# A two-layer encoder trunk in one launch: weight ring of 11 slots instead of 8, and a retention mixer that works on rows not yet divided by their root mean square

## The edit

1. **Ring of 11 slots.** All buffers are laid over one region by hand. Slots 8 to 10 hold attention's and retention's arrays when they hold no expert units, so `x`, the attention heads' arrays, the retention tables, the gain of the retention mixer and of the second expert norm, and the arrays of values and gates lie in ring slots. The order of slots per layer is a table (`MOE_SLOTS`). Layer 0 loads unit 3 after the scores of head 7, unit 4 after the last weighting, 5 to 7 after the first half of the output projection, 8 to 10 after all of it. Layer 1 loads units 0 to 2 ahead of retention unit 4, 3 to 9 as retention frees slots, 10 after the second expert norm has read its gain.
2. **Loads that SP takes over.** The gain of the retention mixer and `consts_odd` are issued by SP behind the first four retention units. The constants' masks are a transfer of their own, behind the attention weights. POOL loads the second gain after `mix0`.
3. **Retention on unscaled rows.** `xn` for `mix1` is rows times gain, without the root mean square r. ACT takes the squares after it has drained the transposes. Values are scaled by r squared, gates by r, and the head norm's sum and factor by r squared and r.
4. **First weight split ahead of the norm.** ACT splits retention unit 0 ahead of the norm's work, DVE two of its four pieces.
5. **`xn` in plain order.** DVE reads and writes in order; PE's stationary operand in transposes and gathers takes every eighth float (`every_eighth`).
6. **Loops over groups and over retention's two trips are written out.** The counts for the number of rounds are two matmuls ahead of the ranks; `sel` for the first group is built ahead of the wait for the number of rounds, for a later group during the group before. `xg` has one buffer.

```diff
-RING = 8
+RING = 11
...
-            return 5 + j % 2, 1 + j % 4
+            return ODD_HIGH[j % 2], ODD_RAW[j % 4]      # ODD_RAW, ODD_HIGH = (0, 6, 4, 1), (2, 3)
...
+        MOE_SLOTS = ((1, 2, 3, 8, 10, 9, 5, 7, 0, 6, 4), (8, 5, 7, 0, 6, 4, 2, 1, 3, 10, 9))
...
@@ sync: layer 0, then retention
-            sp.dma_start(const[:, :], consts).then_inc(const_in, 16)
+            sp.dma_start(const[:, :], consts[:, 0:NFIXED]).then_inc(const_in, 16)
...
+            sp.dma_start(masks[:, :], consts[:, NFIXED:]).then_inc(masks_in, 16)
...
-                sp.wait_ge(even_used, idx + 2 if idx < 3 else EVEN_UNITS)
-                load_expert_part(0, 0, idx)
+                if u < 3:
+                    sp.wait_ge(even_used, u + 2)
+                elif u == 3:
+                    sp.wait_ge(pe_s, PE.at("S7"))
+                elif u == 4:
+                    sp.wait_ge(pe_s, PE.at("O15"))
+                else:
+                    sp.wait_ge(even_used, 6 if u < 8 else EVEN_UNITS)
+                load_expert_part(0, u)
...
             for j in range(4):
-                sp.wait_ge(moe_used[0], n0 * (GROUPS * BODY_UNITS) + (j + 1))
+                moe0_left(odd_parts(j)[1])
                 load_odd(0, j)
+            moe0_left(9)
+            sp.dma_start(gain_o[:, :], ln_mix_o[0:1, :].broadcast_to([P, D])).then_inc(gain_in[0], 16)
+            sp.dma_start(odd[:, :], consts_odd).then_inc(odd_in, 16)
+            for u in range(3):
+                moe0_left(moe_slot(1, u))
+                load_expert_part(1, u)
...
+            for u, used in zip(range(3, RING - 1), (13, 14, 15, 15, 16, 16, 16)):
+                sp.wait_ge(odd_used, 2 + used)
+                load_expert_part(1, u)
+            sp.wait_ge(dve_s, V.at("ffn1:xn1"))
+            load_expert_part(1, RING - 1)
@@ gpsimd
-            pool.dma_start(gain[:, 1, :], bcast(ln_ffn[0:1, :], D)).then_inc(gain_in[1], 16)
...
-            pool.dma_start(gain[:, 0, :], bcast(ln_mix_o[0:1, :], D)).then_inc(gain_in[0], 16)
+            pool.dma_start(gain_e[:, :], bcast(ln_ffn[0:1, :], D)).then_inc(gain_in[1], 16)
...
-            pool.dma_start(gain[:, 1, :], bcast(ln_ffn[1:2, :], D)).then_inc(gain_in[1], 16)
-            pool.dma_start(odd, consts_odd).then_inc(odd_in, 16)
@@ tensor
+            def every_eighth(v, k):
+                return v.rearrange("p (a b) -> p b a", b=DC)[:, k, :]
...
+                nc.tensor.matmul(wk[2][:, 0:32], all_ones, a_[0], start=True, stop=False)
+                nc.tensor.matmul(wk[2][:, 0:32], all_ones, a_[1], start=False, stop=True).then_inc(pe_s, PE.done(f"ct{l}"))
...
-                    with pe.Fori(0, GROUPS) as i:
+                    for i in range(GROUPS):
...
-                                                b[:, k * P:(k + 1) * P], xn[:, c, 4 * half + k, :],
+                                                b[:, k * P:(k + 1) * P], every_eighth(xn[:, c, :], 4 * half + k),
...
-            pe.wait_ge(dve_s, V.at("mix1:xl3"))
+            pe.wait_ge(dve_s, V.at("mix1:xl2"))
             pe.sem_inc(odd_used, 2)
-            with pe.Fori(0, RH // 2) as i:
+            for i in range(RH // 2):
@@ scalar
-            norm_stats("mix1", summed)
+            odd_high_of(0, 0)
+            high_xT("mix1")
+            preload(ACT.Sqrt)
+            act.wait_ge(dve_s, V.at("mix1:xn1"))
+            summed(1)
+            for c in range(TC):
+                root_mean("mix1", c, yr[:, :, :].rearrange("p c n -> p (c n)"))
+                act.wait_ge(act_s, A.at(f"mix1:sa{c}"))
+            nc.scalar.activation(std, ss, ACT.Sqrt, scale=1.0 / D, bias=eps[:, 0:1]
+                                 ).then_inc(act_s, A.done("mix1:std"))
             preload(ACT.Silu)
-            high_xT("mix1")
             for b in range(4):
                 act.sem_inc(odd_drained[b], 1)
...
-                        ins = nc.scalar.activation(vr[:, c, :], b[:, :], ACT.Copy)
+                        act.wait_ge(dve_s, V.at("mix1:rs"))
+                        ins = nc.scalar.activation(vr[:, c, :], b[:, :], ACT.Copy, scale=row_r2[:, c:c + 1])
@@ vector
-                        stt(xn[:, c, :, :], by_eight(src), rstd[:, c:c + 1], by_eight(gain[:, slot, :]),
+                        stt(xn[:, c, :], src, rstd[:, c:c + 1], gain[:, :],
...
+                choose(0)
                 dve.wait_ge(rounds_set[l], 1)
...
-            norm("mix1", summed, 0, gain_in[0])
+            odd_low_of(0, 0, 0)
+            odd_low_of(0, 0, 1)
+            dve.wait_ge(gain_in[0], 16)
+            for c in range(TC):
+                summed(c)
+                tt(xn[:, c, :], total[:, c, :], gain_o[:, :], ALU.mult).then_inc(dve_s, V.done(f"mix1:xn{c}"))
             low_xT("mix1")
+            odd_low_of(0, 0, 2)
+            odd_low_of(0, 0, 3)
...
-                    ts(ms, ss, 1.0 / RV, EPS, ALU.mult, ALU.add).then_inc(O["ms_done"], 1)
+                    link(tt(ms, ss, row_r2, ALU.mult))
+                    ts(ms, ms, 1.0 / RV, EPS, ALU.mult, ALU.add).then_inc(O["ms_done"], 1)
```

More of the change, by code:

```diff
@@ L136, in build, with at @@
         base = (nc.sbuf_base + 31) // 32 * 32
-        ring = sb("ring", [P, RING, UNIT])
-        x = sb("x", [P, TC, D])
-        xn = sb("xn", [P, TC, DC, P])
-        xnT = sb("xnT", [P, DC, SEQ])
-        gain = sb("gain", [P, 2, D])
-        arena = sb("arena", [P, NARENA])
-        const = sb("const", [P, NCONST])
+        AT_A = RING * UNIT
+        NA = 4696
+        AT_XN = AT_A + NA
+        AT_CONST = AT_XN + TC * D
+        AT_SMALL = AT_CONST + 384
+        whole = sb("whole", [P, AT_SMALL + 1008])
         pick = sb("pick", [P, HEADS], F32R)
-        small = sb("small", [P, 1008])
         rounds = sb("rounds", [1, 2], I32)
+        def at(floats, name, shape, dt=F32):
+            return nc.alloc_sbuf_tensor_at(name, shape, dt, offset=base + 4 * floats)[tuple(slice(None) for _ in shape)]
+        ring = at(0, "ring", [P, RING, UNIT])
+        xn = at(AT_XN, "xn", [P, TC, D])
+        const = at(AT_CONST, "const", [P, NFIXED])
+        small = at(AT_SMALL, "small", [P, 1008])
         def C(name, rows=P):
@@ L159, in __call__ @@
                 return a.rearrange(pattern, **dims) if pattern else a
-        def over(name, shape, floats):
-            return nc.alloc_sbuf_tensor_at(name, shape, F32R, offset=base + 4 * floats)
-        AT_FORGET = 2 * TC * 512 + 2 * HEADS * SEQ + 2 * 4 * SEQ
-        AT_X = RING * UNIT
-        AT_XN, AT_XNT, AT_ARENA = AT_X + TC * D, AT_X + 2 * TC * D, AT_X + 3 * TC * D + 2 * D
-        part = [over(f"slot{s}_parts", [P, UNIT], s * UNIT) for s in range(RING)]
-        exh = over("even_x_high", [P, DC, SEQ], 5 * UNIT)
@@ L173, in build @@
[L173 to L181 removed]
+        part = [at(s * UNIT, f"slot{s}_parts", [P, UNIT], F32R) for s in range(RING)]
@@ L898, in keep_running @@
                     for _ in range(n):
-                        nc.tensor.matmul(wk[3][:, :], ident, x[:, 0, 0:512], start=True, stop=True)
+                        nc.tensor.matmul(wk[3][:, :], ident, small[:, 0:512], start=True, stop=True)
                 keep_running(3)
@@ L1310, in experts @@
                 with act.Fori(0, nr) as r:
-                    with act.Fori(0, GROUPS) as i:
+                    for i in range(GROUPS):
                         it = r * GROUPS + i
@@ L1407, in _ @@
             preload(ACT.Sqrt)
-            summed = experts(1, lambda c: act.wait_ge(O[f"out{c}"], RH))
+            _, summed = experts(1, lambda c: act.wait_ge(O[f"out{c}"], RH))
+            preload(ACT.Sqrt)
             norm_stats("fin", summed)
@@ L1574, in _ @@
                 if a < 8:
-                    ins = tt(pr, sc[:, 0:384], C("mla"), ALU.add)
+                    ins = tt(pr, sc[:, 0:384], masks[:, 0:384], ALU.add)
                 else:
@@ L1721, in _ @@
             sinT = odd[:, 256:512][:, None, :].broadcast_to([P, 2, SEQ])
-            with dve.Fori(0, RH // 2) as i:
+            for i in range(RH // 2):
                 def got(name, hp):
```

362 lines of the change are left out of this document (182 added, 180 removed).

## The program it belongs to

```python
for layer in range(2):
    mixer = even_mixer if layer == 0 else odd_mixer
    x = x + mixer(rmsnorm(x, ln_mix), ...)
    x = x + hier_moe(rmsnorm(x, ln_ffn[layer]), ...)
return rmsnorm(x, ln_f)

def odd_mixer(h, w_in, w_out):          # retention, RET_QK = 256, RET_V = 512, 4 heads
    q, k, v, g = split(h @ w_in)
    q = rope(q); k = rope(k) * RET_QK ** -0.5
    o = _rms(retention(q, k, v))        # root mean square over the 512 values of a head
    return (o * silu(g)) @ w_out

def hier_moe(h, ...):                   # 32 experts: gate and up 1024x512, down 512x1024, float32
    ...                                 # group = argmax of 4, experts = top 2 of its 8
    hid = silu(xb @ w_gate[e]) * (xb @ w_up[e])
    return hid @ w_down[e]
```

## Where the time went without the edit

| what | value |
|---|---|
| median of 3 runs | 1361.05 us (1360.0 to 1364.25) |
| profiled execution, its own time | 1359.65 us |
| its span, first to last instruction | 1357.8 us |
| busy share PE, DVE, ACT, POOL | 73%, 25%, 20%, 3% |
| moved | 458.45 MB, mean 338 GB/s |
| instructions | 28880 |

### Its profile

How to read it: one execution, slowest core, us unless ns; L and a number is a source line. 1 busy time by engine, 2 the same in 40 slices (tenths; PEclk the granted TensorE clock), 3 DMA queues, 4 the chain that set the end, 5 groups by cost and what they waited for, 6 DMA issues and landing times.

```text
span 1357.8 us, 28880 instructions
## 1 busy us (share of the span) xinstructions
PE 989.8 (73%) x12800; PEld 730.3 (54%) x12800; DVE 337.2 (25%) x697; ACT 272.4 (20%) x545; POOL 40.2 (3%) x71
## 2 busy tenths in 40 slices
PE   5977997757757576665699999988576666656665
PEld 3954665435544354553588788765354444444443
DVE  3355331111111111111545445431110111111111
ACT  3544230000000000000443543521000000000001
POOL 2013200000000000000000000000000000000000
PEclk8985799988787887988799999998787878979878
DMA  9630059999999999999836645489999999999994
GB/s 326 246 125 0 1 222 428 426 426 426 428 426 425 426 427 426 425 427 426 315 125 220 245 154 185 153 336 426 427 426 427 427 425 427 426 427 426 427 426 197
DMA packets 55173, 458.45 MB, mean 338 GB/s; under 512 B 4960, under 2 KB 14240, under 8 KB 30352
## 3 DMA queue, kind: packets, MB, share of 16 engines
q1 hardware_dynamic: 53936, 452.96, 80.8%
q0 software_dynamic: 1120, 3.68, 0.9%
HBM read 455.58 MB, written 1.05 MB: 336 GB/s over the span
## 4 chain that ended last, share of the span: by engine, by line
DMA 58%; PE 34%; DVE 4%; issue 1%; POOL 1%; ACT 1%; DVEq 0%; SPq 0%; PEldq 0%; POOLq 0%; ACTq 0%
DMA ring<-in_w_down 22%; DMA ring<-in_w_gate 18%; DMA ring<-in_w_up 16%; PE wk L962 5%; PE wk L645 4%; PE wk L649 4%; PE wk L648 4%; PE wk L987 3%; PE wk L632 2%; PE total L645 2%; PE total L649 2%; PE total L648 2%; DMA ring<-in_w_in_e 1%; POOL xn L582 1%; PE wk L946 1%
## 5 line engine op out<-in xcount | busy, mean ns | idle before, releaser
L962 PE MATMUL wk<-ring,arena 128*32 128x128 f32 x8192 | 302.1, 310 | 166.1 <-DMA ring<-in_w_up 87.3
L962 PEld LDWEIGHTS wk<-ring,arena 128*32 128x32 f32 x8192 | 259.7, 125 | 216.6 <-DMA ring<-in_w_up 99.8
L987 PE MATMUL wk<-ring,arena 128*32 128x256 f32 x2048 | 167.1, 481 | 117.6 <-DMA ring<-in_w_down 94.8
L987 PEld LDWEIGHTS wk<-ring,arena 128*32 128x32 f32 x2048 | 74.3, 132 | 194.2 <-issue 175.1
L1695 DVE TENSOR_TENSOR arena<-wk,arena 128x128 f32<-128x128 f32 x64 | 24.0, 375 | 444.2 <-ACT arena L1323 444.2
L1323 ACT ACTIVATE arena<-wk 128x128 f32<-128x128 f32 x64 | 17.8, 278 | 460.2 <-PE wk L962 460.2
L1706 DVE COPY arena<-wk 32x256 f32<-32x256 f32 x128 | 54.3, 424 | 221.2 <-PE wk L987 220.4
L1330 ACT ACTIVATE arena<-wk 32x256 f32<-32x256 f32 x128 | 47.8, 373 | 297.5 <-PE wk L987 296.8
L1462 DVE TENSOR_TENSOR slot_parts<-ring,slot_parts 128x1024 fp32r<-128x1024 f32 (+1 forms) x78 | 97.2, 1302 | 32.4 <-ACT slot_parts L1154 31.0
L1154 ACT ACTIVATE slot_parts<-ring 128x1024 fp32r<-128x1024 f32 (+1 forms) x78 | 81.8, 1114 | 51.7 <-PE wk L645 34.4
L946 PEld LDWEIGHTS wk<-arena,xn 128*128 128x128 f32 x512 | 67.2, 216 | 33.7 <-issue 33.7
(11 more groups left out here) (278 smaller groups left out, 1026.3 us busy)
## 6 DMA issues: line engine op xcount, KB each, us to landing
ring<-in_w_gate SPq DMA_DIRECT2D x64, 2048.0 KB, 35.1
ring<-in_w_up SPq DMA_DIRECT2D x64, 2048.0 KB, 36.1
ring<-in_w_down SPq DMA_DIRECT2D x64, 2048.0 KB, 36.0
ring<-in_w_in_o SPq DMA_DIRECT2D x8, 2048.0 KB, 9.0
ring<-in_w_in_o SPq DMA_DIRECT2D x8, 1024.0 KB, 11.8
ring<-in_w_out_o SPq DMA_DIRECT2D x4, 2048.0 KB, 7.8
ring<-in_w_in_e SPq DMA_DIRECT2D x3, 2048.0 KB, 18.3
ring<-in_w_out_e SPq DMA_DIRECT2D x2, 2048.0 KB, 12.6
```

The lines of the kernel that those rows point to most:

```text
L962: last = nc.tensor.matmul(wk[0][32 * j:32 * j + 32, part * P:(part + 1) * P], xe[:, k, :], w_[:, k, j * P:(j + 1) * P], start=(k == 0), st ...
L987: last = nc.tensor.matmul(wk[3][32 * j:32 * j + 32, 0:256], hidT[:, k, :], wd[:, k, j * 256:(j + 1) * 256], start=(k == 0), stop=(k == 3))
```

## Timing with the edit

Run time went down by 1.5%.

The changed kernel takes 1341.18 us (median, 1339.7 to 1342.38); the kernel before took 1361.76 beside it. The ratio is 0.9847, with a 95% interval of 0.9828 to 0.9866. The profiled execution has a span of 1339.4 us, 18.4 less than before. The forecast was 1340.0 us.

What follows compares the result with a forecast made beforehand. Transfers were taken to bound the experts, PE or chains of small steps the rest. Terms of -21.9 - 15.2 - 2.0 - 0.4 + 19.5 - 0.8 = -20.8 us gave 1340 us; range 1322 to 1352, the forecast's own case 1334 to 1349.

Steps and rivals of the forecast that it cites:

- What bounds: Experts: transfers set the pace; from unit 11's landing to layer 0's last, 84 units take 418.7 us, 4.98 each.
- Ring: Start of each layer's experts: unit 11 lands sooner, -21.9 us in layer 0 and -15.2 us in layer 1.
- Start: Before attention: masks and a gain no longer compete with attention's first weights; -2.0 us, bounds 0 to -2.8.
- Routers: Both routers: savings on DVE, counts and selection against PE's stepped weight loads; -0.2 us a layer, -0.4 in all.
- The upper bound of the working: Routers: stepped weight loads double the 0.12 us of each of 40 passes, +4.8 us a layer; +1.8 was taken.
- Retention's start: Between layer 0's experts and retention: DVE waits for the late gain, so PE starts later; +19.5 us, bounds +18 to +21.
- Rival (a): Retention's start: small transfers pass the queue, so the gain isn't late; +4.0 instead of +19.5 us, 1325 us; chance 0.14.
- Inside retention: Within retention: one trip back, 0.78 us on the chain, goes; -0.8 us.
- Sum: Whole kernel: all terms together give -20.8 us, from 1359.65 to 1338.9 us, a median of 1340 us.
- (b): Experts: written-out loops double the hitches from instruction loading, 14 us come back, 1354 us; chance 0.10.
- (c): Routers and retention's start: stepped weight loads at four times the cost over 96 passes make it slower, 1370 us; chance 0.05.
- (d): Experts: the ring gives nothing as transfers are hidden anyway, only the loss stays, 1377 us; chance 0.01.

Runs made afterwards that it cites:

- e2: Changed kernel with its 11 slots but never more than 8 units ahead, units 3 to 7 of layer 0 waiting for attention's end; 1376.21 us, ratio 1.0098.
- e3: Changed kernel with the two expert norms' rows regrouped: DVE reads with a step, PE's transposes and gathers read in order; 1341.73 us, ratio 0.9842.
- e1: Changed kernel with SP issuing the retention mixer's gain ahead of the first retention unit, into a free row buffer; 1331.66 us, ratio 0.9766.
- b1: Kernel before with SP issuing the retention gain behind the first four retention units, and the last gain behind layer 1's experts; 1380.02 us, ratio 1.0122.
- the changed kernel's second run: The changed kernel timed again with nothing edited, in a later group of runs; 1345.23 us, ratio 0.9873 to the kernel before.
- e5: Changed kernel with the signal freeing four banks for retention's first products given before the squares, root and table load; 1339.81 us, ratio 0.9834.
- c1: Changed kernel with the edits of e1, e5 and e3 together; 1324.42 us, ratio 0.9715.
- c2: Changed kernel with the edits of c1, and the matmuls that only keep PE busy ahead of the gather left out; 1324.12 us, ratio 0.9711.

## Review

### Why the prediction was right, point by point

**What bounds** held: from unit 11's landing to T there are 419.8 us (predicted 418.7, as before), and the landing of one early unit sets the end of a layer.

**Ring.** Rightly worked out. From the first use of a unit to the landing of unit 11, layer 0 took 236.16 - 205.99 = 30.17 us and now 7.8: -22.4 (predicted -21.9). Layer 1 took 23.5 and now 7.4: -16.1 (-15.2). Unit 4 left at 168.18, as read from the earlier trace rows. e2 shows that no other part of the change gives this; how much of it is slots and how much the earlier issue was not run.

**Start.** Attention ends at 182.97 instead of 183.97, -1.0 where -2.0 was taken; inside the bounds. No run tested it alone, and first landings of the same code lay 2.6 us apart.

**Routers: the step that failed.** Predicted -0.2 a layer. From attention's end to the first use it was 205.99 - 183.97 = 22.02 and is 24.35, **+2.3**; in layer 1, from 878.61 to 900.40 and from 875.63 to 899.06, **+1.6**. In all +4.0 instead of -0.4. These 4.4 us are more than the 2.4 by which the forecast missed the span (-18.4 for -20.8): the other terms together came out 2 us better than forecast and hid part of it. The term that was mis-sized is the stepped weight load: 40 passes at 0.046 were taken, from VectorE's 1.4 times. e3 shows it for the 32 gather passes: 0.233 us instead of 0.112, twice, +3.9 at the full clock. For the transposes it is near nothing: eight on the chain took 1.16 us and 1.09 in e3. The upper bound of the working, a doubling, was the right value for four fifths of the passes, and VectorE was the wrong neighbour: its ratio of 1.4 did not carry over to this engine. The Trainium skill (SBUF — State Buffer, Door 1: The DMA port swizzle) has the rule that each access to a new 16-byte line pays. For the gather the measurement agrees with its direction; for the transposes, which read the same rows by the same step, it hardly does. A second thing was overlooked: the filler stood in the kernel before too, and in layer 0 it ended only 0.16 us ahead of the gather, so an earlier selection could win little there.

```profile
196.21 3.66 PE L899 MATMUL wk<-x,const 128*128 128x512 f32 x4
200.03 0.48 PE L946 MATMUL wk<-arena,xn 128*128 128x128 f32 x2 [0.16 <-DVE arena L1675]
```

From the last rank product to the gather the chain went from 3.64 us to 3.14 in layer 0, where the filler ran at the lower clock, and from 3.39 to 1.80 in layer 1, where it ran at the full one.

**Retention's start.** Right in mechanism and size. The gain landed at T + 25.7 (predicted 25.4), PE began at T + 35.2 (36.2): +18.5 against +19.5. e1 and b1 show it from both sides, -13.6 and +16.5 us. That the size agrees within 1 us is partly luck: in the changed kernel's second run the gain landed at T + 23.9 and PE began at T + 33.4, +16.7. Rival (a), that the gain isn't late, is out. In this part one stall was seen but not named as avoidable: the signal behind the squares and the root, 3.4 us (e5).

**Inside retention.** 671.62 to 878.61 was 206.99, 670.09 to 875.63 is 205.54: -1.45 (-0.8).

**Sum.** -1.0 + 2.3 - 22.4 - 16.1 + 1.6 + 18.5 - 1.45 = -18.5; the span fell by 18.4, and what is left (the 84 units of layer 0, +1.1; those of layer 1 with the tail, -1.0) cancels. Predicted -20.8. That the time came within 1.2 us of the forecast owes something to luck, first as the terms' misses partly cancelled, then by the executions: the medians differ by 20.6 us where the profiled executions differ by 18.4, and the second group's ratio (0.9873) is 1344 us on the first's scale, still within the range given for the forecast's case.

**Rivals.** (b) is out: landings stay 5.0 us apart, and the instruction queue moved 1.67 MB, not more. (c) had the place right, but the price was 2 times and not the 3 from which the sum would have turned. (d) is out.

**Left open:** why a transpose hardly pays for the step while a gather pays double.

### What to carry to other kernels

Where a stretch runs at the transfers' rate, find the unit from which the landings keep their even distance, and ask how soon that unit can be issued. Three more slots and the earlier issue that fills them were worth 31 us here: in layer 1 the queue had run dry ahead of the first use (49 GB/s), in layer 0 it had been idle late in attention. Whoever moves a small transfer onto the queue of the big ones must place it by its reader: the same 512 KB held nobody up ahead of the first four units and cost 14 us behind them. When a layout is moved from one engine's access to another's, count the instructions on each side that lie on the path: eight products of VectorE with a step were cheaper than 64 stepped gather loads.

### What the hardware showed that was not expected

- The stepped gather hardly depends on the granted clock: 7.46 us at 1.00 and 7.91 at 0.64. In plain order it does: 3.57 at 1.00 and 5.74 at 0.66.
- VectorE pays the same for a step in writing (1084 ns) as in reading (1112 ns, medians; 691 in order).
- A 512 KB transfer behind 1 and 2 KB pieces landed 10.3 to 12.4 us after its issue, and 44.7 (e1) to 47.2 us (c1, c2) after it when it stood behind a full queue of 2 MB units; each time it landed behind what was issued before it.
- The filler's two matmuls (four passes) took 1.80 us in one execution and 3.1 to 3.6 in another, in the same place of the same code, at a granted clock of 1.00 or about 0.5.
